# A new place for the last nine key units among the gate units of the first stage

**Profile.** The page is one execution under the profiler, slowest core; times in us unless marked ns, Lnnn a source line. Parts: engine busy times, 40 slices in busy tenths (PEclk is TensorE's granted clock), DMA queues, the critical chain, the costliest instruction groups (busy, mean ns, idle before and its releaser), DMA issues.

```text
span 344.6 us, 6228 instructions; the slowest of 8 cores (344.0 to 344.6 us)
## 1 busy us (share of the span) xinstructions
PE 337.1 (98%) x2504; PEld 319.6 (93%) x2504; DVE 174.0 (50%) x389; ACT 152.9 (44%) x279; POOL 89.8 (26%) x79
## 2 busy tenths in 40 slices
PE   8999999999999999999999999999999999999993
PEld 7999999999999987888888999999999999999992
DVE  1374899998723333444447531266444344434442
ACT  1164655203225823555556103477544455444524
POOL 3020552307322201200000202164434324343220
PEclk9999999999999999999999999999999999999999
DMA  6999999784344106953300999999999999990001
GB/s 178 302 338 321 330 323 325 252 236 124 124 122 124 61 2 172 305 170 120 137 13 0 218 292 338 341 334 328 315 318 318 337 337 319 319 320 32 0 3 61
DMA packets 20765, 74.16 MB, mean 215 GB/s; under 512 B 2304, under 2 KB 2560, under 8 KB 20352
## 3 DMA queue, kind: packets, MB, share of 16 engines
q1 hardware_dynamic: 20592, 73.50, 67.0%
q10 hardware_dynamic: 144, 0.26, 0.2%
HBM read 73.22 MB, written 0.52 MB: 214 GB/s over the span
## 4 chain that ended last, share of the span: by engine, by line
PE 95%; ACT 2%; DMA 1%; DVE 1%; issue 1%; ACTq 0%
PE psum L1608 25%; PE psum L1347 19%; PE psum L1315 9%; PE psum L1314 9%; PE psum L1316 9%; PE psum L1570 4%; PE psum L1627 3%; PE psum L1629 3%; PE psum L1633 3%; PE psum L1395 2%; PE psum L1544 2%; PE psum L1497 2%; PE psum L1480 1%; DMA own_block<-x_own 1%; PE psum L1512 1%
## 5 line engine op out<-in xcount | busy, mean ns | idle before, releaser
L1608 PEld LDWEIGHTS psum<-hn_normed,raw 128*128 128x128 f32 x672 | 78.3, 190 | 1.7
L1608 PE MATMUL psum<-hn_normed,raw 128*128 128x130 f32 x672 | 78.4, 274 | 0.0
L657 POOL TENSOR_TENSOR slab_lo<-raw,slab_hi 128x768 fp32r<-128x768 f32 x24 | 43.6, 1817 | 66.3 <-ACT slab_hi L946 66.3
L1347 PE MATMUL psum<-xg,raw 128*128 128x130 f32 (+2 forms) x368 | 47.7, 288 | 0.6 <-DVE xg L1135 0.6
L1347 PEld LDWEIGHTS psum<-xg,raw 128*128 128x128 f32 x368 | 46.2, 197 | 0.9 <-DMA raw<-weights 0.8
L1276 DVE SCALAR_TENSOR_TENSOR acc<-psum,cols,acc 128x128 f32<-128x128 f32 x48 | 16.8, 351 | 46.2 <-ACT acc L977 46.2
L977 ACT ACTIVATE acc<-psum,cols 128x128 f32<-128x128 f32 x48 | 19.3, 453 | 28.9 <-PE psum L1608 28.8
L1314 PE MATMUL psum<-x_hi,wk_hi 128*128 128x256 f32 (+1 forms) x80 | 25.1, 314 | 0.0
L946 ACT ACTIVATE slab_hi<-raw 128x1024 fp32r<-128x1024 f32 x24 | 24.9, 1042 | 0.0
L1315 PE MATMUL psum<-x_lo,wk_hi 128*128 128x256 f32 (+1 forms) x80 | 24.3, 303 | 0.0
L1316 PE MATMUL psum<-x_hi,wk_lo 128*128 128x256 f32 (+1 forms) x80 | 24.3, 303 | 0.0
(11 more groups left out here) (202 smaller groups left out, 656.3 us busy)
## 6 DMA issues: line engine op xcount, KB each, us to landing
raw<-weights SPq DMA_DIRECT2D x114, 512.0 KB, 9.5
early_raw<-weights SPq DMA_DIRECT2D x13, 512.0 KB, 15.4
x_past<-x_past SPq DMA_DIRECT2D x2, 1024.0 KB, 16.6
raw<-weights SPq DMA_DIRECT2D x6, 256.0 KB, 6.9
x_past<-x_past SPq DMA_DIRECT2D x1, 1088.0 KB, 21.0
final_g<-final_norm SPq DMA_DIRECT2D x1, 512.0 KB, 6.7
x_past<-x_past SPq DMA_DIRECT2D x1, 384.0 KB, 11.6
own_block<-x_own SPq DMA_DIRECT2D x1, 324.0 KB, 3.6
```

Of the source, the lines that this page charges most:

```text
L657: e.tensor_tensor(slab_lo[j % SPLITS][:, part], raw_of(("down", j))[:, :, :].rearrange("p k n -> p (k n)")[:, part], slab_hi[j % SPLITS][: ...
L1347: last = e.matmul(psum[:, unit_bank(u), 0:TC - t0], w[:, k, :], xg[:, k, t0:TC], start=k == 0, stop=k == KC - 1)
L1608: last = e.matmul(psum[:, UP_BANKS[j % 3] + which, 0:T], w[:, k, :], normed[:, k, :], start=k == 0, stop=k == KC - 1)
```

**Starting point.**

| | before |
|---|---|
| median of 3 runs | 346.45 us (346.42 to 346.71) |
| the profiled execution's own time | 346.37 us |
| its span on the slowest core | 344.6 us |
| spans of the 8 cores | 344.0 to 344.6 us |
| TensorE busy (matmul) | 337.1 us, 98% |
| VectorE, ScalarE, GpSimd busy | 174.0, 152.9, 89.8 us |
| moved by DMA | 74.16 MB |
| chain that ended last, TensorE's share | 95% |

**Task.**

```python
hn = rms_norm(h, norm1[i])
proj = hn @ w_in[i]
u_conv, u_pool, q, k, v, gates = jnp.split(proj, splits, axis=-1)   # 512 | 256 | 512 | 512 | 512 | 3072
y_a = conv_module(u_conv, ...)        # GLU, causal depthwise conv of 31 taps, LayerNorm, silu, @ w_conv_out
y_b = pool_mixer(u_pool, ...)
att = stick_breaking_attention(q, k, v)          # 4 heads of 128; strictly causal
y_c = att @ w_attn_out[i]
g = jax.nn.sigmoid(gates).reshape(b, l, N_BRANCH, D_MODEL)
mixed = g[:, :, 0] * y_a + g[:, :, 1] * y_b + g[:, :, 2] * y_c
h = h + mixed @ w_o[i]
h = h + gated_conv_mlp(rms_norm(h, norm2[i]), ...)
```

**Change tried.**

`KEYS_AT` says ahead of which of the 34 other units (4 conv, 2 pool, 4 query, 24 gates) each key unit stands. The last chunks of heads 0 and 1 and all chunks but the last ones of heads 2 and 3 move to earlier places; the three steps of the convolution's LayerNorm (`mean`, `var`, `silu`), which hung behind key units, now hang behind fixed units, so that they keep the positions that they had in the list. The splits of the value slabs still hang behind the key units and move with them.

```diff
-KEYS_AT = (9, 10, 15, 15, 16, 16, 25, 26, 29, 31, 33, 34, 34, 34)
+KEYS_AT = (9, 10, 15, 15, 16, 16, 20, 22, 25, 28, 31, 33, 34, 34)
+
+NORM_AFTER = (37, 40, 43)

 KEY_SPLIT_AFTER = (6, 8, 28, 32)
...
     for i in range(s.KC // 2):
         after[keys[second_pair + i]].append(("split", ("value", i)))
     for i, kind in enumerate(("mean", "var", "silu")):
-        after[keys[second_pair + i]].append((kind,))
+        after[units[NORM_AFTER[i]]].append((kind,))
```

**Estimate beforehand.** The prediction took TensorE to bound the kernel where the change acts. It added 2.9 us of waiting for head 2's low part and 0.1 for one more switch to 346.45, giving 349.4 us, range 348.0 to 350.9.

**Outcome.** The kernel now needs 0.87% more time.

| | before | after |
|---|---|---|
| median, 6 runs each | 346.59 us (346.42 to 346.82) | 349.41 us (348.89 to 351.27) |
| ratio, 95% interval | | 1.0087 (1.0073 to 1.010) |
| the profiled execution's own time | 346.37 us | 351.27 us |
| its spans, 8 cores | 344.0 to 344.6 us | 345.4 to 349.5 us |

The kernel is slower by 2.8 us. The profiled execution of the changed kernel happens to be its longest, so its slowest core (core 5) shows more than the median loss. The spread between cores, 0.6 us before, is 4.1 us now: something that differs from core to core has come onto the path. The mean over the cores and the six runs rose less than the slowest core did, from 344.3 (profiled execution before) to 346.4 us of span.

A forecast was written before the change was run, and what follows sets the result against it.

The forecast's parts named there:

- Step 1: TensorE between 75 and 90 us: busy for all 15.00 us at full clock, so a new order can take nothing away.
- Step 2: First key unit of head 2: reached 7.1 us earlier, at about 81.1 us; TensorE waits 2.4 to 3.5 us for its low part.
- Step 3: Gate units on TensorE: a late last gate slab adds up to 0.3 us.
- The other tail: TensorE at the wait for head 2's low part: long enough to lower its clock for a while; no size given.

**Why the prediction had the right time and a wrong reason.**

The prediction was 349.4 us, and 349.41 was measured (346.59 before). The agreement is luck: the term that carried the sum, 2.9 us of waiting for the low part of head 2's key weights, was 0.24 us on the slowest core, and late gate slabs, given up to 0.3 us and left out of the sum, took its place.

**The main cause.** TensorE waits for gate slabs that land late, because the change also moves the loads of the four value slabs ahead of them in the queue. In the profiled execution of the changed kernel the waits were up to 1.2 us ahead of gate 18 and 0.3 to 1.8 us ahead of gate 23, and no such wait stood in this stretch before. The slabs pass through a ring of buffers, and each load needs a free one. A value slab isn't freed until the value products after the last key unit, so each one loaded takes a slot out of the ring for the rest of the stage; with value slabs 0 and 1 loaded earlier, gate 18's slab was issued 6.4 us ahead of the moment in which TensorE was ready for it instead of 16.5, and with value slab 3 in front of it gate 23's was issued 4.1 us ahead instead of 5.8, while on the eight cores gate 18's took 5.9 to 7.4 us to land and gate 23's 4.3 to 5.8. With the value slabs put back at their old places, and the key units left where the change puts them, the kernel took 347.18 us (ratio 1.0013). With only the loads moved forward again and all other work of that kernel unchanged, it took 348.46 us in two runs (0.6% over the kernel before on its chip). The mean over the eight cores' spans, each against the kernel before (for the last two on their own chips), orders them the same way: the change lost 2.1 us, with the old value places 0.75 of that stayed, with only the loads forward 1.9. So the order of the loads accounts for more than half of the loss; the 0.75 us belong to the new order of the key units, and 0.2 us are left for the earlier split work, which two runs can't tell from nothing. Moving the value slabs to the new list places with the key units as before gave 1.0014, but there each of them stood one gate later in the load queue than in the change, the last behind gate 23. So it isn't shown whether the loss needs the new places of the key units as well.

**Step 1, "TensorE is busy without a gap, so nothing can be gained": right.** The matmul work is the same; every microsecond of waiting was added, and all of it is there when the first scores start (4.95 us later between the slowest cores, whose spans differ by 4.9).

**Step 2, "the first key unit of head 2 comes four gates earlier and waits 2.4 to 3.5 us for its low part": the arrival was right, the wait was not.** (By its own ends, 84.7 less 81.1, the upper figure is 3.6.) TensorE was ready at 81.3 (81.1 forecast), the scale ended at 77.8 (78.0), the high part at 78.9 (79.1). But GpSimd's subtraction took 2.36 us and not 4.40, and the wait was 0.24 us (0.23 to 0.37 on the eight cores). I had read the 4.40 as the length beside a busy VectorE. What the rows show is an order of arrival. Before, the subtraction started at 79.63, when VectorE had started a scale at 79.43 and followed it with another product; both had two operands in SBUF, and GpSimd ended 2.2 us after VectorE was through. After, the subtraction started at 79.03 beside tap operations with one operand in PSUM, ran at full speed, and it was VectorE's next scale that was held up: in the kernel with the old value places one such scale, begun at 79.83 while GpSimd worked until 81.59, took 2.85 us instead of 1.22. The rows, core 2 of the kernel before and then core 1 with the old value places:

```profile
79.43 1.22 DVE L1047 TENSOR_TENSOR raw<-raw,own_block 128x1024 f32<-128x1024 f32 x1
80.56 1.24 DVE L1036 TENSOR_TENSOR gate<-gate,rstd 128x1040 f32<-128x1040 f32 x1
...
84.39 2.64 DVE L1081 TENSOR_TENSOR win<-pool_in 128x288 f32<-128x288 f32 x1
```

```profile
79.83 2.85 DVE L1051 TENSOR_TENSOR raw<-raw,own_block 128x1024 f32<-128x1024 f32 x1
...
79.23 2.36 POOL L650 TENSOR_TENSOR wk_lo<-early_raw,wk_hi 128x1024 fp32r<-128x1024 f32 x1 [15.57 <-ACT wk_hi L837]
```

The Trainium skill says this in "SBUF — State Buffer", section "SBUF: two separate sides": of a VectorE instruction with two SBUF inputs and a GpSimd instruction that reads SBUF, the one that starts first gets the shared ports for the whole instruction, and the other is blocked. The traces agree in both directions: 4.40 against 2.36 us on GpSimd, 2.85 against 1.22 on VectorE. This was the step to get right, and the kernel before had it: its second subtraction, begun 0.02 us ahead of a VectorE operation, took 2.35. On core 7 of the same execution even the first subtraction began 0.3 us ahead of the scale and took 2.40, and the scale took 3.18:

```profile
79.26 2.40 POOL L646 TENSOR_TENSOR wk_lo<-early_raw,wk_hi 128x1024 fp32r<-128x1024 f32 x1 [15.51 <-ACT wk_hi L833]
...
79.56 3.18 DVE L1047 TENSOR_TENSOR raw<-raw,own_block 128x1024 f32<-128x1024 f32 x1
```

The prediction read core 2 alone, and its own forecast, a high part ready at 79.1, put the subtraction ahead of that scale too (79.43).

**Step 3, "a late last gate slab adds up to 0.3 us": the right mechanism, far too small, and one place missed.** The prediction gave no working for the 0.3; it is about what gate 23's own landing before, 4.45 us with no slab issued just ahead of it, leaves over the lead of 4.1. Gate 23's slab now follows value slab 3 by 1.8 us and landed 5.8 us after its issue on the slowest core. Value slab 1 and the slabs of gates 18 and 19 are issued within 2.2 us, gate 20's 1.4 us later, and gate 18's landed after 6.9. The slowest of eight cores sets the time, so the longest landing counts, not the usual one: in one execution the wait ahead of gate 23 was 0.26 us on one core and 1.80 on another. With the last value slab moved behind gate 23 that wait was gone on every core; the ratio was 1.0066 instead of 1.0087, with overlapping intervals, and the mean over the cores lost 1.4 us instead of 2.1. The wait for a slab that was left there is gate 18's, 0.5 to 2.3 us on five cores.

**The other tail, "a wait long enough to lower the clock": it happened, at another wait.** The granted clock of core 5 fell after the 1.80 us ahead of gate 23, while core 2, with 1.55 us at the same place, kept the full clock. With the last value slab behind gate 23 it fell on one core after 2.32 us ahead of gate 18. Busy times by stretch, clock third from the end, changed kernel, core 5 and then core 2:

```profile
112.00:118.00 6.00, 4.20 (x24) 3.91 (x23) 1.78 (x2) 1.91 (x3) 2.35 (x1) 0.88 0.36 97
118.00:130.00 12.00, 12.00 (x80) 11.45 (x80) 2.96 (x5) 8.18 (x8) 0.64 (x1) 0.92 0.16 44
```

```profile
112.00:118.00 6.00, 4.45 (x30) 4.16 (x28) 1.78 (x2) 2.76 (x4) 2.07 (x1) 1.00 0.48 135
118.00:130.00 12.00, 12.00 (x84) 11.28 (x83) 3.43 (x5) 8.17 (x8) 0.91 (x2) 1.00 0.13 44
```

Those shares are means over a stretch in which the clock stood partly at 1.2 and partly at 2.4 GHz; gate 23 took 3.61 us there. Of core 5's 4.95 us the three waits are 2.7 (0.24 + 0.64 + 1.80) and the slower gate 1.8 (3.61 - 1.79); about 0.5 is left for the restarts after the waits, one more switch between gates and keys and what else differs between two cores of two executions, which I can't divide further.

What stays open: the last 0.13% (0.75 us by the mean over the cores) with the value slabs at their old places fits the wait of 0.24 to 0.62 us for the low part and the one more switch, but no run takes either away alone. How much of the change's loss in the median run, rather than in the profiled one, is clock and how much is waiting wasn't measured either.

**What to carry to other kernels.**

When work is reordered, follow the loads that hang on it before the arithmetic: in a ring of few slots, count for each load when its slot comes free, which buffers leave the ring for long, and how many transfers are issued just before it, and compare the time left with the longest landing, not with the usual one. Units that use no new buffer, like the key units here, give a short ring its lead: of gate 23's 4.1 us all is the one key unit ahead of it. Spreading them evenly or not is worth nothing on an engine that never waits. A forecast that meets the time proves little: here only the trace told that the waits stood 15 and 33 us behind the place where one was expected, and ended with the landing of a slab and not with GpSimd.

**What the runs showed of the hardware.**

- A wait of 1.80 us in one run and of 2.32 us in another, both in the middle of dense matmuls, was followed by a fall of TensorE's granted clock from 2.4 to 1.2 GHz (means of 0.88 and 0.76 over the 6 and 7 us in which it fell) and by 1.8 and 1.65 us of extra matmul time; waits of 1.59 us and less in these traces were not. So on a core that is always busy such a wait cost 1.7 to 2 times its length.
- A VectorE product of two SBUF operands and a GpSimd subtraction that meet are not slowed in proportion: the later one is held until the earlier is through (2.85 us instead of 1.22 for VectorE, 4.40 instead of 2.36 for GpSimd), so a shift of some 0.5 us in the start (0.3 us ahead on one core, 0.2 us behind on another) decides which of them is late by 2 us. In the kernel before, with two such products back to back, the subtraction took 4.4 to 4.5 us on the five cores where it began 0.1 to 0.2 us behind the first, 3.2 where it began 0.3 us behind (two cores, where the second product was held instead), and 2.4 where it began 0.3 us ahead (one core).
